# A depthwise conv that yields two tokens per matmul column, with the LayerNorm in that layout, and x copies ahead of the GLU stages

### What is the reference?

```python
def conformer_conv(val, gate, w_dw, b_dw, ln_g, ln_b, w_pw, b_pw):
    h = val * jax.nn.sigmoid(gate)
    h = lax.conv_general_dilated(h, w_dw[:, None, :], window_strides=(1,),
        padding=[(CONV_KERNEL - 1, 0)], feature_group_count=CONV_WIDTH) + b_dw   # causal, depthwise, 31 taps
    h = jax.nn.silu(layer_norm(h, ln_g, ln_b))                                    # over the 1024 channels
    return h @ w_pw + b_pw

h = rms_norm(x, pre_norm_g)                                    # x: 16384 tokens x 2048, float32
p = h @ w_in + b_in                                            # 2048 x 5376
q, k, v, g_attn, glu_val, glu_gate, g_conv = split(p)          # 1024, 128, 128, 1024, 1024, 1024, 1024
attn = sliding_window_attention(rope(q), rope(k), v, sinks) * silu(g_attn)   # 16 heads, window 128
conv = conformer_conv(glu_val, glu_gate, ...) * silu(g_conv)
y = concat([attn, conv]) @ w_out + b_out                       # 2048 x 2048
x = x + rms_norm(y, post_norm_g)
```

### What does the change do?

The conv gives each channel two output partitions, for the even and the odd token: the eight shifted copies of 16 channels hold every second token of a half, and one matmul (8 shifts x 16 channels in, 16 channels x 2 tokens out) makes 1024 tokens from 512 columns. Sums, mean, variance, scaling and SiLU keep that layout; the statistics are made by a matrix that sums partitions of the same parity. The normed rows in bf16 then go through four buffers and 16 transfers per half to the layout of the pointwise matmuls, where even tokens stand ahead of odd ones; the merge with the gates puts them in order. The x copies are issued all at once, ahead of the transfers of the GLU stage: after the query transposes in the first half, after the last key and value matmul in the second.

```diff
--- before.py
+++ after.py
@@ -27,27 +27,29 @@
...
@@ -206,12 +209,14 @@
         KVW = mk(O_Z, [16, 256], BF16)
         kT = mk(O_KV, [2, 1152], BF16)
...
-        rs = mk(O_CV, [4, HW], BF16)
-        hglu = [mk(O_CV + 8704 + i * 2560, [HW], BF16) for i in range(2)]
-        diag = [mk(O_CV + 13824 + i * 2048, [8, 4, 32], BF16) for i in range(2)]
+
+        rs = mk(O_CV, [8, HP], BF16)
+        hglu = [mk(O_CV + 8448 + i * 2112, [2, HP], BF16) for i in range(2)]
+        diag = [mk(O_CV + 12672 + i * 2048, [4, 8, 16, 2], BF16) for i in range(2)]
...
-        ysum = [mk(O_MIX + 24576 + i * 2048, [512], F32) for i in range(2)]
-        qsum = [mk(O_MIX + 28672 + i * 2048, [512], F32) for i in range(2)]
+        ysum = mk(O_MIX + 24576, [512], F32)
+        qsum = mk(O_MIX + 28672, [512], F32)
...
         lnb = Bump(O_AT, ARENA)
-        mean_sb = [lnb([512], F32) for _ in range(2)]
-        rstd_sb = [lnb([512], F32) for _ in range(2)]
+        mean_sb = lnb([512], F32)
+        rstd_sb = lnb([512], F32)
         tln = [lnb([512], F32) for _ in range(4)]
+        zr = [mk(O_AT + 16384 + i * 1024, [512], BF16) for i in range(4)]
...
-            def conv_taps(s, c, t2):
-                by = next_bank("cv", 16 * s + 2 * c + t2, a_cv, 16 * s + 2 * c + t2 + 1)
-                if t2 == 0:
+            def conv_taps(s, c, h):
+                by = next_bank("cv", 16 * s + 2 * c + h, a_cv, 16 * s + 2 * c + h + 1)
+                if h == 0:
                     e.wait_ge(v_dg, 8 * s + c + 1)
-                    e.wait_ge(l_rs, 64 * (8 * s + c + 1))
-                for m in range(8):
-                    o = t2 * 512 + 1 + 4 * m
-                    for g in range(4):
-                        mm = e.matmul(out=bank[by][32 * g:32 * (g + 1), :], lhsT=diag[c % 2][:, m, g, :],
-                                      rhs=rs[:, g, o:o + 512], start=(m == 0), stop=(m == 7), tile_position=(0, 32 * g))
+                    e.wait_ge(l_rs, 128 * (8 * s + c + 1))
+                for m in range(4):
+                    for q in range(4):
+                        g = 4 * h + q
+                        mm = e.matmul(out=bank[by][32 * q:32 * (q + 1), :],
+                                      lhsT=diag[c % 2][:, m, g, :, :].rearrange("p c h -> p (c h)"),
+                                      rhs=rs[:, g, 4 * m:4 * m + 512], start=(m == 0), stop=(m == 3), tile_position=(0, 32 * q))
                 mm.then_inc(m_cv, 1)
...
             def layer_norm(s):
-                e.wait_ge(v_const, 4)
-                for t2 in range(2):
-                    e.wait_ge(g_ys, 16 * s + 15 + t2)
-                    wait_bank(4 + t2, "mean", t2, a_mean, 2 * s + t2 + 1)
-                    e.matmul(out=bank[4 + t2], lhsT=ones_f, rhs=ysum[t2], start=True, stop=True).then_inc(m_st, 1)
-                    e.wait_ge(g_qs, 14 * s + 13 + t2)
-                    wait_bank(6 + t2, "var", t2, v_var, 2 * s + t2 + 1)
-                    e.matmul(out=bank[6 + t2], lhsT=ones_f, rhs=qsum[t2], start=True, stop=True).then_inc(m_st, 1)
+                e.wait_ge(v_const, 3)
+                e.wait_ge(g_ys, 16 * s + 16)
+                wait_bank(4, "mean", s, a_mean, s + 1)
+                e.matmul(out=bank[4], lhsT=cp(C_SUM, C_SUM + 128), rhs=ysum, start=True, stop=True).then_inc(m_st, 1)
+                e.wait_ge(g_qs, 15 * s + 15)
+                wait_bank(6, "var", s, v_var, s + 1)
+                e.matmul(out=bank[6], lhsT=cp(C_SUM, C_SUM + 128), rhs=qsum, start=True, stop=True).then_inc(m_st, 1)
...
@@ -630,7 +637,8 @@
                         b = next_bank("pw", 16 * s + 2 * c2 + t2, v_mix, 16 * s + 2 * c2 + t2 + 1)
                         for k in range(8):
                             if c2 == 0 and t2 == 0:
-                                e.wait_ge(a_z, 16 * s + 2 * k + 2)
+                                for i in (16 * s + 2 * k, 16 * s + 2 * k + 1):
+                                    e.wait_ge(l_z[i % 4], 16 * (i // 4 + 1))
                             mm = e.matmul(out=bank[b], lhsT=WHALF[0][c2 // 4][:, k, (c2 % 4) * 128:(c2 % 4 + 1) * 128],
...
-                                e.wait_ge(v_mix, 16 * s + 15)
-                            if j >= 4 and "half" not in met:
-                                met.add("half")
-                                e.wait_ge(v_mix, 16 * s + 16)
+                                e.wait_ge(v_mix, 16 * s + 14)
...
+                                if at_y == 1 and k == 15:
+                                    e.wait_ge(v_mix, 16 * s + 16)
...
             def ln_out(s, c):
-                for t2 in range(2):
-                    e.wait_ge(v_lm, 16 * s + 2 * c + t2 + 1)
-                    e.activation(out=zT[c][:, t2 * 512:(t2 + 1) * 512], in_=tln[(c % 2) * 2 + t2], func=AF.Silu,
-                                 scale=cp(C_LNG + c, C_LNG + c + 1), bias=cp(C_LNB + c, C_LNB + c + 1)).then_inc(a_z, 1)
+                for h in range(2):
+                    n = 2 * c + h
+                    i = 16 * s + n
+                    if i >= 4:
+                        e.wait_ge(l_z[i % 4], 16 * (i // 4))
+                    e.wait_ge(v_lm, i + 1)
+                    e.activation(out=zr[i % 4], in_=tln[n % 4], func=AF.Silu, scale=cp(C_LNG + n, C_LNG + n + 1),
+                                 bias=cp(C_LNB + n, C_LNB + n + 1)).then_inc(a_z, 1)
...
             def layer_norm(s):
-                for t2 in range(2):
-                    e.wait_ge(m_st, 4 * s + 2 * t2 + 1)
-                    e.copy(out=mean_sb[t2], in_=bank[4 + t2]).then_inc(a_mean, 1)
-                for t2 in range(2):
-                    e.wait_ge(v_var, 2 * s + t2 + 1)
-                    e.activation(out=rstd_sb[t2], in_=rstd_sb[t2], func=AF.Sqrt, bias=LN_EPS).then_inc(a_sd, 1)
+                e.wait_ge(m_st, 2 * s + 1)
+                e.copy(out=mean_sb, in_=bank[4]).then_inc(a_mean, 1)
+                e.wait_ge(v_var, s + 1)
+                e.activation(out=rstd_sb, in_=rstd_sb, func=AF.Sqrt, bias=LN_EPS).then_inc(a_sd, 1)
...
+                e.scalar_tensor_tensor(out=hglu[c % 2][:, :, h0 // 2:(h0 + n) // 2],
+                                       in0=ub[i % 2][:, 0:n].rearrange("p (i h) -> p h i", h=2), scalar=1.0,
+                                       in1=vb[i % 2][:, 0:n].rearrange("p (i h) -> p h i", h=2),
                                        op0=ALU.add, op1=ALU.mult)._wait_ge(a_tanh, i + 1).then_inc(v_h, 1)
...
             def layer_norm(s):
-                for t2 in range(2):
-                    i = 2 * s + t2
-                    e.tensor_tensor(out=tln[t2], in0=mean_sb[t2], in1=mean_sb[t2], op=ALU.mult)._wait_ge(a_mean, i + 1).then_inc(v_msq, 1)
-                    e.wait_ge(m_st, 2 * i + 2)
-                    e.tensor_tensor(out=rstd_sb[t2], in0=bank[6 + t2], in1=tln[t2], op=ALU.subtract)._wait_ge(v_msq, i + 1).then_inc(v_var, 1)
-                for t2 in range(2):
-                    i = 2 * s + t2
-                    e.reciprocal(out=rstd_sb[t2], in_=rstd_sb[t2])._wait_ge(a_sd, i + 1).then_inc(v_rstd, 1)
-                e.wait_ge(v_rstd, 2 * s + 2)
+                e.tensor_tensor(out=tln[0], in0=mean_sb, in1=mean_sb, op=ALU.mult)._wait_ge(a_mean, s + 1).then_inc(v_msq, 1)
+                e.wait_ge(m_st, 2 * s + 2)
+                e.tensor_tensor(out=rstd_sb, in0=bank[6], in1=tln[0], op=ALU.subtract)._wait_ge(v_msq, s + 1).then_inc(v_var, 1)
+                e.reciprocal(out=rstd_sb, in_=rstd_sb)._wait_ge(a_sd, s + 1).then_inc(v_rstd, 1)
+                e.wait_ge(v_rstd, s + 1)
...
-                        msl = mixc[8 + c2][:, t2 * 512:(t2 + 1) * 512]
+                        msl = mixc[8 + c2].rearrange("p (i h) -> p h i", h=2)[:, t2, :]
...
+            def residual(s):
+
+                for c in range((NJ, NJ - 1)[s]):
+                    r0 = s * SUP + c * 128
+                    e.dma_start(out=out_d[r0:r0 + 128, :], in_=x_ext[r0 + HALO:r0 + HALO + 128, :]).then_inc(l_cp, 16)
...
                     else:
                         e.wait_ge(g_tail, 8 + c + 1)
                     if w >= 2:
-                        e.wait_ge(l_rs, 64 * (w - 1))
-                    e.dma_start(out=scr[c % 2], in_=hglu[c % 2]).then_inc(l_scr[c % 2], 16)
+                        e.wait_ge(l_rs, 128 * (w - 1))
+                    for h in range(2):
+                        e.dma_start(out=scr[c % 2][:, h * 8 * HP:(h + 1) * 8 * HP].rearrange("c (g n) -> g c n", g=8),
+                                    in_=hglu[c % 2][:, h, :]).then_inc(l_scr[c % 2], 16)
                     if w >= 1:
                         e.wait_ge(m_cv, 2 * w)
-                    e.wait_ge(l_scr[c % 2], 16 * (w // 2 + 1))
-                    for i in range(4):
-                        e.dma_start(out=rs[32 * i:32 * (i + 1), :, 0:HW - i],
-                                    in_=scr[c % 2].rearrange("(g p) n -> p g n", p=32)[:, :, i:HW]).then_inc(l_rs, 16)
+                    e.wait_ge(l_scr[c % 2], 32 * (w // 2 + 1))
```

(156 more changed lines are left out.)

14 lines of the change are left out of this document (3 added, 11 removed).

### Where does the old version spend its time?

How to read it: one execution, slowest core, us unless ns; L and a number is a source line. 1 busy time by engine, 2 the same in 40 slices (tenths; PEclk the granted TensorE clock), 3 DMA queues, 4 the chain that set the end, 5 groups by cost and what they waited for, 6 DMA issues and landing times.

```text
span 1050.2 us, 17881 instructions; the slowest of 8 cores (1035.7 to 1050.2 us)
## 1 busy us (share of the span) xinstructions
PE 1005.3 (96%) x6682; PEld 532.7 (51%) x6682; DVE 534.3 (51%) x921; ACT 383.8 (37%) x999; POOL 214.1 (20%) x216
## 2 busy tenths in 40 slices
PE   5899999999899999999999999999999999999996
PEld 3785445555455444444444744456566544444443
DVE  5475203567658294257545640045787729433334
ACT  4441113554545352055311212255655635302112
POOL 1170000344436300000000000013464440000000
PEclk9899999999989999999999999999999999999999
DMA  9977544699998989977599413368889976983444
GB/s 229 267 128 126 100 81 81 147 185 179 160 211 165 205 164 161 229 183 193 96 144 186 81 20 71 72 145 156 216 186 202 211 169 140 188 170 61 81 70 111
DMA packets 68405, 156.73 MB, mean 149 GB/s; under 512 B 45681, under 2 KB 46065, under 8 KB 57969
## 3 DMA queue, kind: packets, MB, share of 16 engines
q0 software_dynamic: 8928, 80.74, 45.0%
q1 hardware_dynamic: 59394, 74.85, 28.6%
HBM read 188.99 MB, written 36.83 MB: 215 GB/s over the span
## 4 chain that ended last, share of the span: by engine, by line
PE 81%; DMA 9%; DVE 4%; ACT 2%; issue 1%; SPq 1%; POOL 1%; DVEq 0%; ACTq 0%; POOLq 0%
PE psum L663 17%; PE psum L582 11%; PE psum L494 11%; PE psum L511 9%; PE psum L516 9%; PE psum L387 5%; PE psum L528 5%; DMA arena<-x_ext 4%; PE psum L634 3%; DMA arena<-w_out 3%; PE psum L366 2%; PE psum L447 2%; PE psum L384 2%; PE psum L562 1%; DMA arena<-scr 1%; PE psum L545 1%
## 5 line engine op out<-in xcount | busy, mean ns | idle before, releaser
L663 PE MATMUL psum<-arena 128*128 128x512 bf16 x1024 | 222.6, 379 | 0.0
L663 PEld LDWEIGHTS psum<-arena 128*128 128x128 bf16 x1024 | 99.9, 98 | 118.9
L511 PE MATMUL psum<-arena 128*128 128x352 bf16 (+1 forms) x768 | 122.7, 314 | 0.0
L516 PE MATMUL psum<-arena 128*128 128x352 bf16 (+1 forms) x768 | 120.7, 310 | 0.0
L582 PE MATMUL psum<-arena 128*128 128x512 bf16 x512 | 111.5, 379 | 0.0
L494 PE MATMUL psum<-arena 128*128 128x512 bf16 x512 | 111.0, 379 | 0.0
L782 ACT ACTIVATE arena<-psum,arena 128x128 f32<-128x128 f32 x256 | 91.1, 380 | 29.2 <-DVE arena L1063 29.2
L511 PEld LDWEIGHTS psum<-arena 128*128 128x128 bf16 x768 | 73.1, 99 | 42.4 <-issue 6.7
L1055 DVE COPY_PREDICATED psum<-arena,psum 128x1024 f32<-128x1024 uint16 x32 | 38.7, 1209 | 109.8 <-PE psum L545 109.8
L516 PEld LDWEIGHTS psum<-arena 128*128 128x128 bf16 x768 | 75.1, 98 | 37.8
L1181 DVE TENSOR_TENSOR arena<-psum,arena 128x512 f32<-128x512 f32 x64 | 43.5, 688 | 82.9 <-PE psum L663 71.7
(11 more groups left out here) (132 smaller groups left out, 1217.7 us busy)
## 6 DMA issues: line engine op xcount, KB each, us to landing
arena<-w_in POOLq DMA_DIRECT2D x12, 2048.0 KB, 16.0
arena<-x_ext SPq DMA_DIRECT2D x18, 1024.0 KB, 11.7
arena<-w_in POOLq DMA_DIRECT2D x15, 1024.0 KB, 9.9
out<-arena POOLq DMA_DIRECT2D x15, 1024.0 KB, 8.6
arena<-w_out POOLq DMA_DIRECT2D x6, 2048.0 KB, 21.5
scr<-arena SPq DMA_DIRECT2D x16, 264.0 KB, 3.9
arena<-scr SPq DMA_DIRECT2D x16, 264.0 KB, 3.8
arena<-scr SPq DMA_DIRECT2D x16, 263.8 KB, 4.8
```

The lines of the kernel that those rows point to most:

```text
L511: mm = e.matmul(out=bank[bv][:, 0:n], lhsT=wbuf[:, k, o:o + 128], rhs=XT[s][:, k, st:st + n], start=(k == 0), stop=(k == 15))
L516: mm = e.matmul(out=bank[bg][:, 0:n], lhsT=wbuf[:, k, o + 128:o + 256], rhs=XT[s][:, k, st:st + n], start=(k == 0), stop=(k == 15))
L663: mm = e.matmul(out=bank[b], lhsT=MIX[:, k, j * 128:(j + 1) * 128], rhs=rhs[:, k, :], start=(k == 0), stop=(k == 15))
```

### How fast was the old version?

| what | us |
|---|---|
| median of 3 runs (lowest, highest) | 1055.35 (1054.12, 1072.1) |
| the profiled execution, its own time | 1051.74 |
| its span on the slowest core (all cores: 1035.7 to 1050.2) | 1050.2 |
| TensorE busy / share of the span | 1005.3 / 96% |
| VectorE, ScalarE, GpSimd busy | 534.3, 383.8, 214.1 |
| the conv's matmuls, busy, and share of the chain that ended last | 60.4, 5% |
| TensorE's wait for the shifted copies, both in the first half | 7.3 in 2 waits |
| attention gates of the first half, start and duration | 112.85, 55.42 |
| LayerNorm statistics of the first half on TensorE, start and end | 362.80, 366.43 |

### What happened to the run time?

Slower: a run takes 8.3% more time than it did.

The changed kernel takes 1141.02 us (median of 4 runs, 1137.28 to 1144.34) against 1054.73 us before, a ratio of 1.0835 with a 95% interval of 1.0768 to 1.0903: 8% slower, where 3% faster was forecast. The profiled execution took 1144.34 us.

The account below looks back on a forecast made before the run. The prediction took TensorE, busy 96% of the span, as the bound. Gains of 28.6, 3.5 and 7 us, together 39, less 8 of new costs leave 31 us: 1024 us forecast, 8 times in 10 between 1011 and 1040.

Parts of the forecast that it names:

- 2 us per half: Before the pointwise matmuls: cost of 16 row transfers through four buffers pacing ScalarE, 4 us in all.
- 3.6 us of slack: Before the pointwise matmuls: time between the last SiLU's end at 397.9 and the pointwise's start at 401.5.
- 3.3 us from the halved reciprocal: Before the pointwise matmuls: one reciprocal instead of two gives 3.3 us more slack for the row transfers.
- the strongest way to the other side: Row transfers hold back the pointwise 15 us a half, copies hold first GLU weights 12 us: 42 against 39, 1058 us.
- 4 us, in front of the first transposes: Start of the GLU: first eight x copies may still run before the first transposes and shifted copies, costing 4 us.
- the wait for shifted copies in the first GLU stage: First GLU stage: x copies moved ahead should leave most of TensorE's 7.3 us wait, a gain of 7 us.
- The conv's 28.6 us: Conv in the GLU stages: 32 matmuls instead of 64 per group, 16 groups at 1.79 us, 28.6 us less.
- The premise: GLU stages: TensorE's work stands almost end to end, so work taken from it should come off the end.
- The statistics, 3.5 us in the forecast: LayerNorm: two fp32 statistics matmuls per half instead of four, 1.75 us less, twice, 3.5 us.
- the two terms: Conv in the GLU stages, 28.6 us less, and LayerNorm statistics, 3.5 us less.

Follow-up runs that it names:

- the conv alone: Changed kernel without the row transfers and with each x copy again behind its channel group: 1054.02 us, ratio 1.0018 to the kernel before.

### Why was the prediction wrong?

The main cause of the 8% is the 16 row transfers per half, which carry the normed rows to the layout of the pointwise matmuls. Without them the kernel took 1066.1 us instead of 1141.0 (1.0141 times the time before instead of 1.0835), 75 of the 86 us lost. The prediction priced them at 2 us per half, from a store of 264 KB that took 3.9 us in the median, against 3.6 us of slack and 3.3 us from the halved reciprocal. The step that failed is that price. A median over the whole kernel is not the price beside weight loads: the transfers landed in 2.8 us with the engines free and in up to 27.3 us beside the loads of the output weights. In 20 us with both under way the engines served 210 packets from the queue of the loads and 208 from that of the rows: one for one, 1.54 us for 16 KB of weights, then 59 ns for 1 KB of rows. With the weights cut to 4 KB packets, nothing else changed, the same count was 558 to 545 in 14 us and the kernel took 31 us less. The page "DMA: Bandwidth & Descriptors" of the Trainium skill (section "Queues, rings and completion order") says that each engine goes round the queues it has work for at packet granularity, a packet being typically 9 to 17 descriptors. The traces agree with the going round, with those two counts beside it; whether a packet of the trace is one of the page's, or a single descriptor, no run shows. The prediction had both queues in view ("queue behind weights") and named the stall of ScalarE, which writes the rows into four buffers that the transfers must empty, but gave it 15 us a half and only as the strongest way to the other side; it was 41.3 and 35.6 us, and the time came out above that way's 1058 us too.

The x copies ahead of the GLU stage were priced at 4 us, in front of the first transposes. They cost 24.5 us, and not there: the load of the first GLU weights, issued while the copies ran, took 52 us. For the last 40 of them every second of its 16 KB packets came behind a 64 KB packet of a copy, some 6 us. With the copies in 4 KB packets this wait was 1.6 us, but the shifted copies behind them in their own queue came 14.5 us late, and the kernel was only 11 us faster. The forecast's way to the other side named this stall, at 12 us. Seven of the copies were also to run in the second half's projections, where the prediction saw no cost; the attention gates there lost 7.3 us, 4.3 of it waiting for their weights, a wait that was gone with the copies in 4 KB packets. That the wait for shifted copies in the first GLU stage would go was right: no such wait was left there, though one of 4.0 us came up in the second.

The conv's 28.6 us were nearly right as matmul time (1.91 instead of 3.65 us per group; the next row starts 3.47 us after the conv's, not 3.58, which gives 27.8) and wrong as time off the end. The premise, work in the GLU stages stands almost end to end so that less of it shortens them by as much, did not hold: the conv had hidden a chain behind the last gate matmul of a group, tanh on ScalarE, the GLU product and the attention's masked weights on VectorE. Shorter, it uncovers it: TensorE waited 12.0 us for the masked weights in the changed kernel, 0.3 before, and conv and values of a group fell by 0.66 us, not 1.79. Conv and statistics without the row transfers were 9.6 us faster than the kernel before when the x copies were left out of both, against the 32.1 us of the two terms. With the x copies in their old places they gave nothing: the kernel took 1.0018 times the time before, because TensorE came earlier to shifted copies that came no earlier, 20.9 us of waiting instead of 7.3.

The statistics, 3.5 us in the forecast, shrank as matmul time (two fp32 matmuls per half instead of four, 1.91 instead of 3.63 us in the first half), but a wait of 0.93 us per half for the variance on VectorE is new behind them, and the LayerNorm stages became only 0.4 and 0.5 us shorter.

Not settled: how the late shifted copies of the conv alone divide between the x copies, the transfers' own longer packets (below) and their number, eight per group instead of four, which SyncE took 3.6 us or more to issue instead of 1.7 or more; with the x copies gone there was no such wait.

### What carries over to other kernels?

Price a transfer by what the other queues move in the same stretch and by packets: a small packet that took turns with a large one cost the large one's time here, 1.5 us, however short it was itself. Before shortening work on the bound engine, ask which chain on the others it had covered: the gain is the time until that chain becomes visible, 0.66 of 1.79 us here. A bulk copy that is moved out of one stage's way can stand in the way of another's loads, for 24.5 us here.

### What did the runs show of the hardware?

The 64 KB packets of the x copies took 2.5 us in the median when one copy was issued per channel group, and 6.1 us when eight copies were issued at once on all eight cores: 39.5 us of each engine's time before, 90.4 us after, for the same bytes. Put back one behind each group, beside the new conv, they took 2.5 us again.

The shifted copies have packets of 8440 bytes, each to one partition, in place of four of 2106 to 2112. The long ones took 1.0 us in the median, the short ones 0.09 to 0.17 us: 7.1 us of each engine's time per channel group against about 4.8, for the same bytes. Why was not tried.

The gaps cost more than themselves: in the gap ahead of the first GLU stage the granted clock was 0.53, which with 1 standing for 2.4 GHz is close to the lower level (1.2 GHz, 0.5), after TensorE had stood still for it, and the first 16 matmuls behind it took 4.67 us instead of 2.56. The two long pointwise stages ran at 0.70 and 0.73 and their matmuls were busy 31.5 and 30.8 us instead of 27.6.
